# A hybrid attention and state-space trunk on one core: the rope's sums and roots in a stage of their own, token sums first, slab scaling over more steps

## The chip, the cores and the metric

The kernel runs on one core of a Trainium2 chip. The metric is the device time of one execution in microseconds (us), the median of several runs; lower is better. Engines are named as in the profile: PE is TensorE (PEld its weight loads), DVE VectorE, ACT ScalarE, POOL GpSimd, SP the queue that issues most loads.

## The reference

Two layers are applied to a sequence of 512 tokens and a context of 256, both of width 1024, in 32-bit floats. The first combines windowed attention with a bidirectional state-space scan. The second, where the change lies, is differential attention:

```python
q, k, v, g = jnp.split(h @ w_in, 4, axis=-1)      # 1024 columns each
q = rms_norm(q.reshape(bsz, length, C_HEADS, 2, HEAD_DIM), q_norm)
k = rms_norm(k.reshape(bsz, length, C_HEADS, 2, HEAD_DIM), k_norm)
...
q = apply_rope(q, cos, sin)
k_all = jnp.concatenate([ck, apply_rope(k, cos, sin)], axis=1)
...
p = jax.nn.softmax(s, axis=-1)
a = (p[:, 0] - lam * p[:, 1]).astype(v.dtype)
...
o = rms_norm(o, head_norm) * (1.0 - lambda_init)
return (o.reshape(g.shape) * jax.nn.silu(g)) @ w_out
```

The root of the norm of q and k is a factor per token and head (64 columns), so the kernel can rotate first and multiply by it last. The layer's result times a gate is added to x.

## The kernel before

**One list, five streams.** `STAGES` is a list of named stages; each engine goes through it in order and does its own part of each stage, with semaphores between engines. So the place of a stage in the list sets the order on every engine that has a part in it. `stages_layer1` writes the list of the second layer.

**Projections as seven products.** The 1024 input rows by 4096 columns are split into eight slabs of 512 columns, in the order k1, q1, v1, g1 of the first half (n = 0) and of the second (n = 1). The token tiles (128 tokens; 0 to 3 sequence, 4 and 5 context) go in pairs. Each slab and pair is multiplied by a scheme with seven products (`pr`, numbers 0 to 6, eight matmuls of 256 columns each, L1205) in place of eight. It needs sums of token blocks (`sa`, four per pair, POOL, L2156 to L2164) and sums of slab blocks (`tw`, four per slab, POOL, L2174 to L2184), which the products 1 to 4 and 6 read. Products 0, 1, 2 and 6 are copied out of PSUM by ACT (L1918), 3, 4 and 5 are added to such copies by DVE (L1713). Two banks hold all this: products 0, 2, 4 and 6 build up in one, 1 and 3 in the other, and product 5 takes the other one when DVE has done the add of product 3. Product 2 needs the copy of 0, product 3 the copy of 1.

**Norm and rope of a tile.** When the adds of a q or k tile are done, ACT squares it (`post`, L1931). In the stage `rope`, DVE sums the squares of each head (L1585), does the rotation (L1288, four times L1297, L1299; one instruction, L1285, for context tiles), waits for the root, and multiplies by it (L1598). POOL's part of the same stage is the root (`inverse_root`, L2087 and L2088) between them. The first `rope` also makes tables (`gain_tables`, L1304 and L1310) and the product that lambda needs; ACT's first copy of a product waits for the tables.

**Attention steps.** After three slabs there are 32 steps, one for each of 8 heads and 4 query tiles (step n is head n // 4, tile n % 4). A step issues the scores of both components (`sc1`, L1233), row maxima on DVE (L1617), exponentials on ACT (`exp1`, L2051), the combination on DVE (`comb1`, L1732 to L1736), and for the step before it the transposes (`ptr1`, L1246) and the product with v (`pv1`, L1256), which ACT squares (L2065) and DVE scales (L1745). The transposes of step n wait for DVE's scaling at the end of step n - 1; the scores of step n + 1 wait for the exponentials of step n. In between stand `STEP_PRODUCTS[n]` products of the remaining slabs in steps 0 to 19, and from step 20 on the first parts of the output projection (`out1a`, `out1b`, L918). `hq` and `hk` turn the next head's q and k (L935); they use one of the two banks. `hnorm` (POOL's root, then DVE L1753) stands at the end of steps 5, 9, 13 and so on; `otr` turns a finished head.

**End.** `wscale` (DVE, L1683) multiplies the two output slabs by the gate, eight row blocks each; `out1a` reads a slab only when all eight are done. The second output slab goes into the place that the last product of `g1` frees, at the end of step 19; SP issues four loads of x there first, then the slab (L839).

Of the kernel before, what the change touches and what calls it, by code (L numbers as in the profile page):

```python
# [240 lines left out]
STEP_PRODUCTS = [4, 4, 3, 4, 3, 4, 6, 4, 4, 6, 4, 4, 6, 4, 4, 6, 3, 1, 3, 3]  # L241
# [17 lines left out]

def stages_layer1():  # L260
    st = [("k1", 0, 4), ("norm", 1, NX - 1), ("k1", 0, 5)] + [("tw", 0, j) for j in range(4)]
    st += [("trn", 1, k, 0) for k in range(KD)]
    st += [("sa", 0, 0), ("sa", 0, 1), ("rope", "k1", 0, 4), ("sa", 0, 2), ("sa", 0, 3), ("rope", "k1", 0, 5)]
    st += [("sa", 1, j) for j in range(4)]
    turns = {10: ("hk", 0, 1), 13: ("hk", 0, 0), 17: ("hq", 0)}
    ropes = []
    for s in range(3):
        for j, piece in enumerate(slab_products(s)):
            if ropes and piece[-1][0] == "post" and len(ropes) >= 2:
                st.append(ropes.pop(0))  # L270
            st += piece
            if ropes and j % 3 == 2:
                st.append(ropes.pop(0))
            ropes += [("rope",) + u[1:] for u in piece if u[0] == "post" and u[1] != "g1"]
# [4 lines left out]
    assert not ropes  # L279
# [5 lines left out]
    out_turn = {11: 0, 13: 1, 15: 2, 19: 3, 23: 4, 27: 5, 31: 6}  # L285
    for _ in range(4):
        st += fill.pop(0)
    for n in range(len(work)):
# [12 lines left out]
        turned = 1  # L301
        for j, piece in enumerate(now):
            heads = [("rope",) + u[1:] for u in piece if u[0] == "post" and u[1] != "g1"]
            while heads and len(ropes) >= 2:
                st.append(ropes.pop(0))
                turned -= 1
            st += piece
            if j == 0:
                st.append(("comb1", h, t))
            elif ropes and turned > 0:  # L310
                st.append(ropes.pop(0))
                turned -= 1
            ropes += heads
        if ropes and turned > 0 and len(now) < 3:
            st.append(ropes.pop(0))
# [4 lines left out]
        st += [("wscale", m // KD, m % KD) for m in range(3 * (n - 17), 3 * (n - 16)) if 0 <= m < 2 * KD]  # L320
# [168 lines left out]
SA = ordinal(("sa",))  # L489
GATES = list(GATE)  # L490
# [30 lines left out]
def build(nc, ins, out):  # L521
# [10 lines left out]
    with ExitStack() as ctx:  # L532
# [134 lines left out]
        ss_h, rs_h = stat[:, 36:48], stat[:, 48:60]  # L667
        ss_o, rs_o = stat[:, 60:92], stat[:, 92:124]
# [607 lines left out]
        def _(dve):  # L1276
# [43 lines left out]
            for stage in STAGES:  # L1320
# [236 lines left out]
                elif kind in ("q", "rope"):  # L1557
                    if kind == "rope":
                        stage, kind, a = a, a[0], a[1:]
                    n = HEADU[stage]  # L1560
                    groups = 10 if kind == "q" else 8
                    t = a[-1]
                    if n == 0:
                        dve.wait_ge(rope_in, 16)
                        dve.wait_ge(yadd_done, len(STEPS))
                        dve.wait_ge(intra_ready, QUADS)
                        wait_done(dve, ("ga", 3, 1))
                        gain_tables(rope_t, rope_raw, qkw[:, 0:64], qkw[:, 64:128])

                        V.tensor_copy(stat[:, 186:187], ones[:, 0:1]).then_inc(pads_ready, 1)  # L1570
                    if stage == ("k1", 0, 4):
# [9 lines left out]
                    sq = (qk_sq if kind == "q" else sq1[n % 2])[:, 0:groups * HD]  # L1581
# [3 lines left out]
                    V.tensor_reduce(ss_h[:, 0:groups], sq.rearrange("p (h d) -> p h d", d=HD), AXX, ALU.add  # L1585
                                    ).then_inc(head_ss, 1)
                    if kind == "q":
                        buf, ta = qk[:, t % 2, :], rope_a
# [634 lines left out]
```

## Time and profile before

| | us |
|---|---|
| median of 3 runs (1148.59 to 1151.29) | 1150.41 |
| the profiled execution | 1146.93 |
| its span, first to last instruction | 1145.0 |
| PE busy in the span | 1078.2 |
| DVE busy | 647.6 |
| ACT busy | 366.1 |
| POOL busy | 267.5 |

The mean granted clock of PE is 0.98 of full speed. Layer 1 runs from about 672 us to the end; its first three slabs to 790, the steps with products from 790 to 1023. In a row of the timeline the bracket at the end is the time that the engine sat idle before the instruction, and what released it. Rows of one line that follow each other are merged, with their count, so a merged row's time can include short gaps.

### The profile page before, as it was taken

What the parts mean: (1) busy time and instruction counts of PE and PEld (TensorE: products, weight loads), DVE (VectorE), ACT (ScalarE), POOL (GpSimd) and SP (SyncE); (2) the same over time, 40 slices, a digit from 0 to 9 for tenths busy, and PEclk for the clock granted to TensorE, in tenths of its full rate; (3) what the DMA queues carried; (4) which work ended last, traced back from release to release, by engine and by line L of the source; (5) the groups of instructions that cost most, each with busy time, mean ns of one, the idle gap of its engine ahead of it and who ended that gap; (6) DMA issues with size and microseconds to landing.
All of it is one profiled execution on the core that took longest, in us unless ns stands there. A gap on an engine that the chain in (4) does not pass through costs nothing. (4 is left out here: it accounts for less than half of the span.)

```text
span 1145.0 us, 13240 instructions
## 1 busy us (share of the span) xinstructions
PE 1078.2 (94%) x4708; PEld 684.1 (60%) x4708; DVE 647.6 (57%) x1288; ACT 366.1 (32%) x872; POOL 267.5 (23%) x212
## 2 busy tenths in 40 slices
PE   4999999999999999999999977899999899996998
PEld 2665656565454445555444456787887678774663
DVE  0356667587636467766301256742577674466673
ACT  1522113245323345544101121112453333343450
POOL 0201000397523000000000058733225432100000
PEclk9899999999999999999999989999999999998999
DMA  9912341577560110010030122022202210221001
GB/s 354 332 16 88 135 157 37 170 264 264 205 251 0 56 56 1 1 56 1 1 128 19 50 92 74 1 73 75 74 1 74 71 40 1 75 87 61 1 1 74
DMA packets 50981, 100.63 MB, mean 88 GB/s; under 512 B 4388, under 2 KB 6309, under 8 KB 50917
## 3 DMA queue, kind: packets, MB, share of 16 engines
q1 hardware_dynamic: 44997, 88.77, 22.1%
q10 hardware_dynamic: 5664, 10.84, 2.5%
q0 software_dynamic: 256, 0.18, 0.4%
q8 instruction: 39, 0.64, 0.2%
q14 instruction: 25, 0.20, 0.1%
HBM read 93.38 MB, written 6.40 MB: 87 GB/s over the span
## 5 line engine op out<-in xcount | busy, mean ns | idle before, releaser
L918 PE MATMUL ps<-hT,ring 128*128 128x512 f32 (+1 forms) x512 | 169.8, 486 | 1.2 <-ACT pool_mem L1865 0.7
L1205 PE MATMUL ps<-ring,hT 128*128 128x256 f32 x608 | 141.8, 389 | 18.5 <-DVE pool_mem L1713 15.2
L2087 POOL TENSOR_SCALAR stat<-stat 128x8 f32<-128x8 f32 (+3 forms) x52 | 20.1, 386 | 584.4 <-ACT pool_mem L1818 208.7
L1205 PEld LDWEIGHTS ps<-ring,hT 128*128 128x128 f32 x608 | 116.1, 194 | 37.9 <-issue 20.8
L918 PEld LDWEIGHTS ps<-hT,ring 128*128 128x128 f32 x512 | 95.9, 190 | 66.3 <-issue 60.3
L1205 PE MATMUL ps<-ring,xs_all 128*128 128x256 f32 x432 | 100.2, 389 | 8.1 <-issue 5.0
L1205 PEld LDWEIGHTS ps<-ring,xs_all 128*128 128x128 f32 x432 | 83.4, 195 | 21.8 <-issue 10.3
L1106 PE MATMUL ps<-ring,hT 128*128 128x512 f32 x192 | 88.4, 594 | 0.0
L1178 PE MATMUL ps<-ring,hT 128*128 128x512 f32 x192 | 85.9, 592 | 0.0
L2088 POOL TENSOR_TENSOR stat<-stat 128x8 f32<-128x8 f32 (+3 forms) x52 | 65.8, 1266 | 4.3
L1617 DVE TENSOR_REDUCE stat<-ps 128x1 f32<-128x768 f32 x64 | 60.9, 952 | 9.8 <-PE ps L1233 9.7
L2051 ACT ACTIVATE xs_all<-ps,stat 128x768 f32<-128x768 f32 x64 | 57.4, 904 | 14.5 <-DVE stat L1618 14.1
L1403 DVE SCALAR_TENSOR_TENSOR pool_mem<-ps,halftap,pool_mem 128x254 f32<-128x254 f32 (+3 forms) x96 | 59.1, 616 | 3.4
L1178 PEld LDWEIGHTS ps<-ring,hT 128*128 128x128 f32 x192 | 35.5, 190 | 40.2 <-issue 40.2
L918 PE MATMUL ps<-ring,pool_mem 128*128 128x512 f32 x128 | 57.7, 594 | 1.1 <-ACT pool_mem L2071 0.8
L918 PE MATMUL ps<-ring,hT 128*128 128x512 f32 x128 | 56.0, 593 | 0.0
L1703 DVE TENSOR_TENSOR pool_mem<-ps,pool_mem 128x512 f32<-128x512 f32 x12 | 8.3, 692 | 84.2 <-PE ps L1178 84.2
L1256 PEld LDWEIGHTS ps<-y_all,pool_mem 128*128 128x128 f32 x384 | 48.9, 195 | 7.3 <-issue 5.0
L1106 PEld LDWEIGHTS ps<-ring,hT 128*128 128x128 f32 x192 | 33.7, 190 | 30.5 <-issue 30.5
L1598 DVE TENSOR_TENSOR pool_mem<-pool_mem,stat 128x512 f32<-128x512 f32 (+1 forms) x26 | 39.3, 1510 | 19.0 <-POOL stat L2088 18.8
L1256 PE MATMUL ps<-y_all,pool_mem 128*128 128x128 f32 x384 | 48.9, 278 | 0.0
L2137 POOL TENSOR_TENSOR pool_mem<-xs_all,dcd 128x1024 f32<-128x1024 f32 x10 | 19.0, 1902 | 118.0 <-ACT xs_all L1858 115.0
(222 smaller groups left out, 1691.3 us busy)
## 6 DMA issues: line engine op xcount, KB each, us to landing
ring<-in_mod_w_dram SPq DMA_DIRECT2D x10, 2048.0 KB, 8.7
ring<-in_od_w_in_dram SPq DMA_DIRECT2D x8, 2048.0 KB, 7.9
ring<-in_ev_w_in_dram SPq DMA_DIRECT2D x7, 2048.0 KB, 8.8
pool_mem<-la_rows_dram SPq DMA_DIRECT2D x24, 512.0 KB, 7.4
ring<-in_ev_w_out_dram SPq DMA_DIRECT2D x4, 1536.0 KB, 6.6
ring<-in_od_w_out_dram SPq DMA_DIRECT2D x2, 2048.0 KB, 10.5
ring<-in_mod_w_dram ACTq DMA_DIRECT2D x1, 2048.0 KB, 9.1
xs_all<-in_x_dram SPq DMA_DIRECT2D x4, 512.0 KB, 12.8
```

The source lines that it names most:

```text
L918: mm = pe.matmul(bank[:, 0:width], lhs_of(k), rhs_of(k), start=(k == 0), stop=(k == count - 1))
L1106: mm = pe.matmul(bank, hT[:, k, t * P:(t + 1) * P], w[:, k, :], start=(k == 0), stop=(k == KD - 1))
L1178: mm = pe.matmul(bank, src[:, t * P:(t + 1) * P], slab_ap(("out0", n, k // 6))[:, k % 6, :], start=(k == 0), stop=(k == KM - 1))
L1205: mm = pe.matmul(bank[:, 0:NSPLIT], left[:, k, :], right[:, k, :], start=(k == 0 and i in (0, 1, 5)), stop=(k == KSPLIT - 1), skip_group_c ...
L1256: mm = pe.matmul(bank[:, 2 * P:3 * P], probT1[:, j, :], v1v[:, j, h * P:(h + 1) * P], start=(j == 0), stop=(j == NT - 1))
L1403: ins_ = V.scalar_tensor_tensor(out=dst[:, lo:hi], in0=src[:, lo + j - 2:hi + j - 2], scalar=tap(j), in1=dst[:, lo:hi], op0=ALU.mult, op1= ...
L1598: V.tensor_tensor(buf.rearrange("p (h d) -> p h d", d=HD), ta[:, 0:groups * HD].rearrange("p (h d) -> p h d", d=HD), rs_h[:, 0:groups].uns ...
L1617: link(V.tensor_reduce(rmax[:, r:r + 1], pair(n)[:, 0:TOK], AXX, ALU.max))
L2051: A.activation(prob1[:, c, :], pair(n)[:, 0:TOK], ACT.Exp, bias=nmax[:, r:r + 1], scale=SCALE, accum_out=rsum[:, r:r + 1]).then_inc(prob1_ ...
L2087: link(G.tensor_scalar(dst, src, 1.0 / count, EPS, ALU.mult, ALU.add))
L2088: return G.tensor_tensor(dst, dst, neg_half[:, 0:dst.shape[1]], ALU.pow)
L2137: G.tensor_tensor(xw.rearrange("p (h d) -> p h d", h=B_HEADS), x3, ends.unsqueeze(2).to_broadcast([P, B_HEADS, HD]), ALU.mult).then_inc(xw ...
```

## The change

A stage `heads` takes the sum of squares (DVE) and the root (POOL) out of `rope`. It stands one product after the squares that it reads; the rope follows later. The sums and roots lie in a ring of eight places in `dcd`, so that several can be under way. DVE's first `heads` now does the tables and the lambda product.

In the opening, the third and fourth slab sums of k1 (`tw` 2 and 3) move behind the first token sums: `tw` 0, 1, `sa` 0, 1, `heads`, `sa` 2, `tw` 2, `sa` 3, `heads`, `tw` 3, then the second pair's `sa`. In the slabs, ropes stand after products 0 and 2 of the next pair instead of after 1 and before 5. In the steps, one rope stands after the second product and, in steps with four or more, one after the fourth. `STEP_PRODUCTS` is written anew with the same total of 80; steps 16 and 17 have one product each (3 and 1 before).

The scaling of the output slabs, three row blocks at the end of each of steps 17 to 22 before, now stands at the end of steps 17, 18, 19 (slab 0: 3, 3, 2) and 21, 22, 23 (slab 1: 3, 3, 2).

```diff
-STEP_PRODUCTS = [4, 4, 3, 4, 3, 4, 6, 4, 4, 6, 4, 4, 6, 4, 4, 6, 3, 1, 3, 3]
+STEP_PRODUCTS = [4, 5, 5, 4, 4, 3, 5, 5, 4, 5, 5, 4, 5, 5, 4, 5, 1, 1, 3, 3]
...
+def head_stages(piece, name):
+
+    return [(name,) + u[1:] for u in piece if u[0] in ("post", "k1") and u[1] != "g1"]
...
-    st = [("k1", 0, 4), ("norm", 1, NX - 1), ("k1", 0, 5)] + [("tw", 0, j) for j in range(4)]
+    st = [("k1", 0, 4), ("norm", 1, NX - 1), ("k1", 0, 5), ("tw", 0, 0), ("tw", 0, 1)]
     st += [("trn", 1, k, 0) for k in range(KD)]
-    st += [("sa", 0, 0), ("sa", 0, 1), ("rope", "k1", 0, 4), ("sa", 0, 2), ("sa", 0, 3), ("rope", "k1", 0, 5)]
+    st += [("sa", 0, 0), ("sa", 0, 1), ("heads", "k1", 0, 4), ("sa", 0, 2), ("tw", 0, 2), ("sa", 0, 3),
+           ("heads", "k1", 0, 5), ("tw", 0, 3)]
     st += [("sa", 1, j) for j in range(4)]
...
+    squares, ropes = [], [("rope", "k1", 0, 4), ("rope", "k1", 0, 5)]
     for s in range(3):
         for j, piece in enumerate(slab_products(s)):
-            if ropes and piece[-1][0] == "post" and len(ropes) >= 2:
+            st += piece
+            st += squares
+            squares = head_stages(piece, "heads")
+            if ropes and j % 7 in (0, 2):
                 st.append(ropes.pop(0))
...
+    scale_turn = {17: (0, 3), 18: (3, 6), 19: (6, 8), 21: (8, 11), 22: (11, 14), 23: (14, 16)}
...
+        waiting = ropes
+        two = len(waiting) > 1 and len(now) > 3
+        ropes = waiting[1 + two:]
         for j, piece in enumerate(now):
...
             st += piece
+            st += squares
+            squares = head_stages(piece, "heads")
+            ropes = ropes + head_stages(piece, "rope")
             if j == 0:
                 st.append(("comb1", h, t))
...
+            if j == min(1, len(now) - 1) and waiting:
+                st.append(waiting[0])
+            if j == 3 and two:
+                st.append(waiting[1])
+        st += squares
+        squares = []
...
-        st += [("wscale", m // KD, m % KD) for m in range(3 * (n - 17), 3 * (n - 16)) if 0 <= m < 2 * KD]
+        st += [("wscale", m // KD, m % KD) for m in range(*scale_turn.get(n, (0, 0)))]
...
+                elif kind == "heads":
+                    n = HEADU[a]
...
+                    if n >= NT + HEAD_RING:
+                        dve.wait_ge(qk_ready, n - HEAD_RING + 1)
+                    dve.wait_ge(head_sq, n + 1)
+                    V.tensor_reduce(ring_h[n % HEAD_RING][:, 0:8], sq1[n % 2].rearrange("p (h d) -> p h d", d=HD),
+                                    AXX, ALU.add).then_inc(head_ss, 1)
+                elif kind == "rope":
+                    n = HEADU[a]
+                    sub, t = a[0], a[2]
+                    if n > NT:
+                        dve.wait_ge(qk_ready, n)
+                    buf, w = odd_rows(*a), int(sub == "k1")
+                    ropes(buf, 8, rope_t1[:, w], qkw[:, 128 + 64 * w:192 + 64 * w], t, rope_a1, rope_b1)
+                    dve.wait_ge(head_rstd, n + 1)
+                    V.tensor_tensor(buf.rearrange("p (h d) -> p h d", d=HD),
+                                    rope_a1.rearrange("p (h d) -> p h d", d=HD),
+                                    ring_h[n % HEAD_RING][:, 8:16].unsqueeze(2).to_broadcast([P, 8, HD]), ALU.mult
+                                    ).then_inc(qk_ready, 1)
...
+                elif kind == "heads":
+                    n = HEADU[a]
+                    pool.wait_ge(head_ss, n + 1)
+                    if n >= NT + HEAD_RING:
+                        pool.wait_ge(qk_ready, n - HEAD_RING + 1)
+                    here = ring_h[n % HEAD_RING]
+                    inverse_root(here[:, 8:16], here[:, 0:8], HD).then_inc(head_rstd, 1)
```

## Rows read from the trace of the kernel before

**Rows 1.** The page, part 1: busy time, share, instructions of each engine.

```profile
PE 1078.2 (94%) x4708; PEld 684.1 (60%) x4708; DVE 647.6 (57%) x1288; ACT 366.1 (32%) x872; POOL 267.5 (23%) x212
```

**Rows 2.** PE's waits: line <- releaser: us in total, times, longest.

```profile
PE ps L1205 <- DVE pool_mem L1713: 15.2, 5, 4.8
```

**Rows 3.** PE's timeline: start, duration, engine, line, form, count, [idle before <- releaser].

```profile
692.49 5.42 PE L1205 MATMUL ps<-ring,hT 128*128 128x256 f32 x24 [2.48 <-DVE pool_mem L1713]
713.03 3.36 PE L1205 MATMUL ps<-ring,hT 128*128 128x256 f32 x8 [4.77 <-DVE pool_mem L1713]
738.35 7.42 PE L1205 MATMUL ps<-ring,hT 128*128 128x256 f32 x24 [2.96 <-DVE pool_mem L1713]
880.05 0.85 PE L1246 MATMUL ps<-consts,xs_all 128*128 128x128 f32 x6 [1.00 <-issue]
916.26 2.80 PE L1205 MATMUL ps<-ring,hT 128*128 128x256 f32 x8 [4.42 <-DVE pool_mem L1713]
925.75 5.42 PE L1205 MATMUL ps<-ring,xs_all 128*128 128x256 f32 x24 [1.79 <-DVE pool_mem L1759]
1040.15 2.93 PE L1233 MATMUL ps<-dcd,consts 64*128 64x512 f32 x8 [8.71 <-ACT xs_all L2051]
```

**Rows 4.** PE in stretches: us, busy (count), granted clock, DMA share, GB/s.

```profile
692.50:697.70 5.20, 5.20 (x24) 1.00 0.00 0
713.00:715.00 2.00, 1.97 (x5) 0.50 1.05 404
```

**Rows 5.** Timeline of all engines around steps 20 to 23.

```profile
1023.50 1.56 PE L1233 MATMUL ps<-dcd,consts 64*128 64x512 f32 x8
1026.40 3.70 PE L918 MATMUL ps<-ring,pool_mem 128*128 128x512 f32 x8 [0.30 <-DVE ring L1683]
1036.27 0.69 DVE L1683 TENSOR_TENSOR ring<-ring,pool_mem 128x512 f32<-128x512 f32 x1 [9.93 <-DMA ring<-in_od_w_out_dram]
1049.27 1.56 PE L1233 MATMUL ps<-dcd,consts 64*128 64x512 f32 x8
1056.77 1.56 PE L1233 MATMUL ps<-dcd,consts 64*128 64x512 f32 x8
```

**Rows 6.** The chain that ended last: start, us, what.

```profile
1024.07 12.18 DMA ring<-in_od_w_out_dram
```

**Rows 7.** DMA issues: count, KB each, median us to landing.

```profile
xs_all<-x_rows_dram SPq DMA_DIRECT2D x4, 512.0 KB, 5.6
```

**Rows 8.** Timelines of DVE and POOL: two ropes and a root.

```profile
709.80 2.75 DVE L1598 TENSOR_TENSOR pool_mem<-pool_mem,stat 128x512 f32<-128x512 f32 x1 [0.47 <-POOL stat L2088]
...
714.90 0.90 DVE L1297 TENSOR_TENSOR pool_mem<-pool_mem 128x128 f32<-128x128 f32 x4
715.12 1.77 POOL L2088 TENSOR_TENSOR stat<-stat 128x8 f32<-128x8 f32 x1
715.83 0.69 DVE L1299 TENSOR_TENSOR pool_mem<-pool_mem 128x512 f32<-128x512 f32 x1
```

**Rows 9.** Timelines of DVE and POOL: the gain tables beside slab sums.

```profile
673.31 6.02 DVE L1310 TENSOR_TENSOR pool_mem<-pool_mem,bc 128x64 f32<-128x64 f32 x4
675.60 3.60 DVE L1310 TENSOR_TENSOR pool_mem<-pool_mem,bc 128x64 f32<-128x64 f32 x2
675.56 2.33 POOL L2184 TENSOR_TENSOR ring<-ring 128x1024 f32<-128x1024 f32 x1
...
680.66 0.62 DVE L1310 TENSOR_TENSOR pool_mem<-pool_mem,bc 128x64 f32<-128x64 f32 x4
```

**Rows 10.** Timelines of PE, DVE and POOL: step 4, and two head norms.

```profile
830.52 1.56 PE L1233 MATMUL ps<-dcd,consts 64*128 64x512 f32 x8
836.20 1.02 DVE L1736 SCALAR_TENSOR_TENSOR xs_all<-xs_all,stat 128x768 f32<-128x768 f32 x1
...
849.79 0.20 POOL L2087 TENSOR_SCALAR stat<-stat 128x4 f32<-128x4 f32 x1
...
905.45 0.69 DVE L1753 TENSOR_TENSOR pool_mem<-pool_mem,stat 128x512 f32<-128x512 f32 x1 [0.65 <-POOL stat L2088]
```

More of the change, by code:

```diff
@@ L278, in stages_layer1 @@
                 st.append(turns[j])
-    assert not ropes
+    assert not ropes and not squares
     fill = [piece for s in range(3, len(IN_SLABS)) for piece in slab_products(s)]
@@ L300, in stages_layer1 @@
         now = [fill.pop(0) for _ in range(STEP_PRODUCTS[n])] if n < len(STEP_PRODUCTS) else [outs.pop(0)]
-        turned = 1
+        waiting = ropes
+        two = len(waiting) > 1 and len(now) > 3
+        ropes = waiting[1 + two:]
         for j, piece in enumerate(now):
[L303 to L306, printed above, removed]
             st += piece
+            st += squares
+            squares = head_stages(piece, "heads")
+            ropes = ropes + head_stages(piece, "rope")
             if j == 0:
                 st.append(("comb1", h, t))
[L310 to L315, printed above, removed]
+            if j == min(1, len(now) - 1) and waiting:
[4 more added lines that the diff above has]
+        squares = []
         if n >= 1:
@@ L489 @@
 SA = ordinal(("sa",))
+HEAD_RING = 8
 GATES = list(GATE)
@@ L667, in build @@
         ss_h, rs_h = stat[:, 36:48], stat[:, 48:60]
+        ring_h = [dcd[:, TOK + 16 * j:TOK + 16 * (j + 1)] for j in range(HEAD_RING)]
         ss_o, rs_o = stat[:, 60:92], stat[:, 92:124]
@@ L1556, in _ @@
                                            ).then_inc(done_sem(unit), 1)
[L1557 to L1571, printed above, removed]
+                elif kind == "heads":
+                    n = HEADU[a]
+                    if a == ("k1", 0, 4):
                         dve.wait_ge(rope1_in, 16)
@@ L1580, in _ @@
                         V.tensor_reduce(lam_e[:, 0:2], l4[:, :, 0, :], AXX, ALU.add).then_inc(lam_ready, 1)
-                    sq = (qk_sq if kind == "q" else sq1[n % 2])[:, 0:groups * HD]
+                        dve.wait_ge(lam_ready, 1)
+                    if n >= NT + HEAD_RING:
[15 more added lines that the diff above has]
+                                    ).then_inc(qk_ready, 1)
+                elif kind == "q":
+                    n = HEADU[stage]
+                    groups, t = 10, a[-1]
+                    if n == 0:
+                        dve.wait_ge(rope_in, 16)
+                        dve.wait_ge(yadd_done, len(STEPS))
+                        dve.wait_ge(intra_ready, QUADS)
+                        wait_done(dve, ("ga", 3, 1))
+                        gain_tables(rope_t, rope_raw, qkw[:, 0:64], qkw[:, 64:128])
+                        V.tensor_copy(stat[:, 186:187], ones[:, 0:1]).then_inc(pads_ready, 1)
                     if n >= 1:
@@ L2101, in _ @@
                             pool.dma_start(dst, src.partition_broadcast(P)).then_inc(bc_in, 16)
-                elif kind in ("q", "rope"):
-                    n = HEADU[a if kind == "rope" else stage]
-                    groups = 10 if kind == "q" else 8
+                elif kind == "q":
+                    n = HEADU[stage]
                     pool.wait_ge(head_ss, n + 1)
```

26 lines of the change are left out of this document (8 added, 18 removed).

## The prediction

> **What bounds the kernel now.** I read the page's busy times first, then TensorE's waits, its timeline through layer 1, and DVE and POOL around each gap. TensorE is busy for 94% of the span [rows 1], so a change can gain only at its gaps. The wait that leads the list is layer 1's: combination adds by DVE, L1713, 15.2 us in five [rows 2]. In the timeline these are the gaps before 692.49, 713.03, 738.35 and 916.26, and one more, 8.71 us, before 1040.15 waits for a softmax exponential [rows 3]. Each is followed by slow matmuls: the granted clock is 0.50, the lower of the two levels (1.2 GHz of 2.4), so eight matmuls after 713.03 take 3.36 us and 24 after 738.35 take 7.42; after the shorter gap at 692.49, 2.48 us, the clock stayed at 1.00 and 24 took 5.42 [rows 3, 4]. I charge 1.6 us to a gap of 2.9 us or more. A product (eight matmuls) costs 5.20 / 3 = 1.73 us at the full clock [rows 4].
>
> The profiled execution took 1146.93 us (span 1145.0 and 1.9 around it), 3.5 below the median of the runs. I work the sum on the profile and then move it to the median.
>
> **The spread scaling: a gain.** The second output slab's load is issued at 1024.07 and lands 12.18 us later, at 1036.25 [rows 6]; the first scaling of it stands in DVE's queue at the end of step 19 and starts at 1036.27, so step 20's row maximum, exponential and TensorE's next scores all wait behind it [rows 5]. The gap is 8.71, and the eight score matmuls behind it take 2.93 us instead of 1.56, which makes 10.1 [rows 3, 5]. Now this instruction stands at the end of step 21. Steps here last 7.5 us (starts at 1049.27 and 1056.77), step 20 starts at 1023.50, so DVE reaches it near 1039, after the landing [rows 5, 6]. SP's order is the same: four loads of x (5.6 us each, median [rows 7]), issued just ahead of the slab; step 20's add needs the first of them near 1030. The last two scalings stand before step 24, which reads them, as those of slab 0 do before step 20 now, where TensorE waited 0.30 us [rows 5]. So -9.8, taken as -10 us, between -8.7 and -10.1.
>
> **What bounds the moved work: two queues and a port.** A rope costs DVE three instructions like that at 715.83, 0.69 us, and a group of four, 0.90, which makes some 3.0 us; a root costs POOL some 2.3, 1.77 of it in its second instruction [rows 8]. While POOL runs a long add, DVE's instructions with two SBUF inputs stand still, and at each end of a POOL instruction just one gets in. In the gain tables four instructions that take 0.62 us together, took 6.02: the second starts at 675.60, as POOL goes from one instruction to the next at 675.56, and it and the third take 3.60 [rows 9]. A rope's multiply at 709.80, released by a root behind which POOL had a slab sum, took 2.75 us [rows 8]. Before the change POOL does roots while DVE does the rope's first instructions, and those run free (0.69 at 715.83 under the root's instruction of 715.12 [rows 8]). After the change the root is done earlier, and slab sums (2.33 us [rows 9]) fall beside the rope's six blockable instructions.
>
> The Trainium skill, SBUF — State Buffer, Who interferes with whom, says that a DVE instruction with two SBUF inputs contends with any GpSimd instruction that reads SBUF, and the later one blocks fully. Taken to the letter, the roots would block too, and by that the ten or so ropes that meet one would each cost up to 1.8 us more. The rows decide against that part: 0.69 us under a root.
>
> **Opening of layer 1** (now 672 to 744). E is the end of a pair's product 6.
> First pair: POOL now runs two slab sums, then two token sums, so products 1 and 2 start about 4 us earlier. But product 3 needs the third token sum, behind the first root. POOL reaches that root at 675.8 and waits for DVE's tables, 3 us; then root, token sum, slab sum, token sum, second root, slab sum: the second rope's multiply is blocked until 691.9 and stands before add 3. Product 5, which needs add 3's bank, starts near 693.0, now 692.49: +0.5, and +1.6 for the clock, as the gap is now 4 us.
> Second pair of k1: root (a) ends at E+2.9, the slab sum at E+5.3, root (b) at E+7.65. DVE has one or two instructions of rope (a) done when that slab sum starts, and ends rope (a) at E+7.4. Then the next two slab sums, released by products 2 and 4, run back to back from E+8.1 to E+12.9 and let one instruction of rope (b) pass between. Add 3 comes at E+14.95; product 5, ready at E+8.65, starts at E+15.5: a gap of 6.85 + 1.6. The gap at 713.03, 4.77 + 1.4, falls away: +2.3. If DVE passed freely between POOL's instructions, rope (b)'s multiply would still wait for root (b) and then for one slab sum: gap 2.5, that is -3.7.
> q1, first pair: one token sum beside rope (b), gap 1.45 (0 if it slips past). Second pair: as before, with one more token sum ahead: gap 7.85 + 1.6, at best 3.9 + 1.6, against 2.96 + 2.0 now: +4.5 or +0.5.
> Sum +10.6 with one instruction a boundary, -0.9 with free passing, about -11 with no blocking at all. The gain tables are the nearest row and show one a boundary; I take +8.
>
> **Steps 4 to 11.** Per step DVE's fixed chain is two maxima and the combination, which waits for the exponentials and ends some 6.6 us after the step's start (from 830.52 to 837.2) [rows 10].
> Step 5, the largest new wait: POOL's queue is now root, slab sum, root, and then the root for the head norm. The first root's sum follows the combination, at 8.2 us into the step; 2.3 + 2.4 + 2.3 + 1.6 put the head norm's root at 16.9. Before the change it starts right after one root, at 849.79; the later one, behind two slab sums, costs DVE 0.65 at 905.45 [rows 10]. DVE waits for it in order, with step 6's maxima behind it, whose exponentials hold ACT, whose copy of product 1 holds product 3's bank. Step 6 starts at 9.6; product 3 starts 11.8 into it instead of 6.5: +5.2, +1.6 clock; this is a queue, not a port.
> Step 7: a rope late in step 6 delays DVE's scaling of the step's attention output, for which the next transposes wait, 3.4 (1.3 without blocking). That chain shows at 880.05 now, 1.00 [rows 3]. Step 5 has 0.6 of it.
> Step 9: two ropes, two slab sums: product 5 waits 4.65 + 1.6, or nothing if free. Its head norm waits behind a root again, 5.4 us into step 10: product 1 of v1 waits 2.75.
> Sum 0.6 + 6.8 + 3.4 + 6.25 + 2.75 = 19.8 (13.5 without blocking in step 9, 11.5 without any). Gone: 1.00 + 4.42 with 1.6 for the clock + 1.79 = 8.8 at 880, 916 and 925 [rows 3]. So +11 to +2.7; I take +8, as blocking is what the tables show, less what neighbouring waits may share.
>
> **Steps 14 to 18.** One slab sum beside a combination, 0.7; steps 16 and 17 hold one product each, and DVE's gate sum, scalings and maxima there exceed TensorE's 5.8 to 6.1 us: +2.1, at best 0. I take +2.
>
> **Costed at nothing.** The longer order on SP, the ring of eight statistics and its waits (the reader eight ropes back has ended), the extra wait for the lambda sum (below 0.2 us, inside the tables' 3 us).
>
> Sum: -10 + 8 + 8 + 2 = +8 on 1146.93, that is 1155; with the median's 3.5, 1158.5.
>
> **Rivals.** A: free passing. DVE slips several instructions in at each boundary; opening -0.9, steps +2.7, late 0, scaling -9.8: -8, on the median 1142 (1135 to 1147). For it: the tables' fourth instruction ended 0.13 us after the third (679.33 and 679.20), so two short ones passed there; against: the first two, one at each end [rows 9].
> B: ropes and slab sums don't meet, and the roots' early place removes the opening's gaps: -11 + 2.7 - 9.8, on the median 1132. For it: the four gaps of [rows 3] that end with L1713 follow a rope's multiply that had waited for its root, as at 709.80 [rows 8]. Against: the tables again [rows 9].
> C: the queues cost what the scaling gains, 1148.1 to 1152.7. For it: the head norm's two waits and their clock (+9.6) with the scaling (-9.8) and an opening at its lower bound come to -1.
> That the root is no longer waited for may also not come true: in the second pairs root (b) still stands behind a slab sum; that is inside the forecast.
> Forecast (slower): 0.60; A 0.20; B 0.09; C 0.11. My steps are worked over some 150 us, so each of the sums can be off by half.
>
> The range goes from A's 1135 to 1172, the sum of all upper ends (10.6 + 11 + 2.8 - 8.7 = +15.7, 1166 on the median) with 6 us over for more gaps that slow the clock. A measurement of this kernel tells 0.2%, 2.3 us, from no change: faster 0.29, same 0.11, slower 0.60.
>
> **What would show it.** No gap over 1 us at step 21's scores (scaling right). Rope instructions of 2 us and more in pairs, ended by POOL's slab sums, and product 5 of the second pairs of k1 and q1 starting 4 us late or more (opening right). L1753 of step 5 with an idle of some 6 us released by POOL, and a gap before product 3 of step 6 (queue right). The forecast is wrong if ropes there last 3 us, or if the first head norm waits under 2 us.

## The result and the profile after

The kernel after took **1159.61 us** (median; 1157.82 to 1161.83) against 1150.24 (1148.59 to 1151.29) for the kernel before on the same chip: a ratio of 1.0084, 95% interval 1.0062 to 1.0105, so 9.4 us slower. The profiled execution took 1159.87 us, its span is 1158.0 and its mean granted clock 0.978.

The page of the kernel after, part 1, as [rows 1]:

```profile
PE 1084.6 (94%) x4708; PEld 687.0 (59%) x4708; DVE 646.7 (56%) x1288; ACT 366.1 (32%) x872; POOL 262.6 (23%) x212
```

Against [rows 1] every engine runs the same number of instructions; what changed is when. TensorE's 6.4 us more are slower matmuls (mean granted clock 0.978 here, 0.982 before). TensorE's waits (line <- releaser: us in total, times, longest) answer to [rows 2]; a line of layer 1's products that was L1205 is now L1215, the adds' L1713 is L1733.

```profile
PE ps L1215 <- DVE pool_mem L1733: 22.7, 5, 7.0
PE ps L1215 <- ACT ring L1938: 5.9, 3, 3.6
PE ps L1215 <- DVE y_all L1733: 3.1, 2, 2.6
```

TensorE's timeline of the kernel after (start, us, line, form, count, [idle before <- releaser]), which answers to [rows 3]:

```profile
690.60 7.10 PE L1215 MATMUL ps<-ring,hT 128*128 128x256 f32 x24 [3.28 <-DVE pool_mem L1733]
709.96 8.21 PE L1215 MATMUL ps<-ring,hT 128*128 128x256 f32 x24 [5.35 <-DVE pool_mem L1733]
727.57 5.42 PE L1215 MATMUL ps<-ring,hT 128*128 128x256 f32 x24 [2.50 <-DVE pool_mem L1733]
746.94 6.80 PE L1215 MATMUL ps<-ring,hT 128*128 128x256 f32 x24 [7.04 <-DVE pool_mem L1733]
763.25 7.11 PE L1215 MATMUL ps<-ring,hT 128*128 128x256 f32 x24 [2.61 <-DVE y_all L1733]
...
790.11 0.63 PE L945 MATMUL ps<-consts,pool_mem 128*128 128x128 f32 x4 [0.61 <-DVE y_all L1733]
...
878.81 3.14 PE L1215 MATMUL ps<-ring,pool_mem 128*128 128x256 f32 x8 [3.63 <-ACT ring L1938]
891.63 0.85 PE L1256 MATMUL ps<-consts,xs_all 128*128 128x128 f32 x6 [2.88 <-issue]
927.71 3.42 PE L1215 MATMUL ps<-ring,hT 128*128 128x256 f32 x8 [4.51 <-DVE pool_mem L1733]
940.78 7.10 PE L1215 MATMUL ps<-ring,xs_all 128*128 128x256 f32 x24 [2.13 <-ACT pool_mem L1938]
...
1049.69 3.70 PE L928 MATMUL ps<-ring,pool_mem 128*128 128x512 f32 x8 [0.31 <-DVE ring L1703]
```

The 8.71 us gap of [rows 3] is gone: after 1049.69 the one wait above a microsecond is 1.42 us before the last transposes, 1.43 in the kernel before. In its place stand five gaps in the opening that an add of VectorE ends, 20.8 us together, where [rows 3] has three of 10.2, and four in the steps, 13.2 us, where [rows 3] has three of 7.2. TensorE's granted clock in stretches (us, busy (count), granted clock, DMA share, GB/s), behind the gaps of 5.35, 2.50 and 2.61 us:

```profile
709.00:713.00 4.00, 3.04 (x7) 0.50 0.02 6
727.50:735.00 7.50, 7.43 (x35) 1.00 0.00 1
763.20:770.00 6.80, 6.75 (x24) 0.75 0.00 0
```

0.50 is the lower of the two levels, as in [rows 4]; the 24 matmuls after 709.96 take 8.21 us instead of 5.42.

For all comparisons I cut layer 1 at three events of TensorE: the first product of the first key slab (671.90 in the kernel after), the transposes of the first query head (790.11), and the first product on an output slab (1049.69). **Opening**, **steps** and **end** are the stretches between them and to the end of the span; ahead of the first event no two of these traces differ by more than 4 us, and that part is not the change's. Each number is the difference of two starts in one profiled execution.

| kernel | opening | steps | end | profiled run, us | median, us |
|---|---|---|---|---|---|
| before | 104.9 | 248.8 | 118.6 | 1146.93 | 1150.24 |
| after | 118.2 | 259.6 | 108.3 | 1159.87 | 1159.61 |

So the change cost 13.3 us in the opening and 10.8 in the steps, gave 10.3 at the end, and its first product starts 0.8 earlier (672.73 before): +13.0 by the two traces.

### The profile page after: what moved, and what is told of

The parts are those of the page before. It is cut to its first block and busy times, and to the rows that moved or that the text cites. A ratio compares the mean times of both kernels' runs of the same rounds, so it can differ in the third digit from the quotient of the medians.

```text
span 1158.0 us, 13225 instructions
## 1 busy us (share of the span) xinstructions
PE 1084.6 (94%) x4708; PEld 687.0 (59%) x4708; DVE 646.7 (56%) x1288; ACT 366.1 (32%) x872; POOL 262.6 (23%) x212
## 5 line engine op out<-in xcount | busy, mean ns | idle before, releaser
L1215 PE MATMUL ps<-ring,hT 128*128 128x256 f32 x608 | 147.6, 399 | 28.2 <-DVE pool_mem L1733 22.7
L1215 PEld LDWEIGHTS ps<-ring,hT 128*128 128x128 f32 x608 | 120.3, 202 | 49.6 <-issue 31.1
L2107 POOL TENSOR_SCALAR stat<-stat 128x1 f32<-128x1 f32 (+2 forms) x32 | 9.1, 284 | 493.0 <-ACT pool_mem L1838 209.5
L1215 PE MATMUL ps<-ring,xs_all 128*128 128x256 f32 x432 | 100.7, 389 | 8.6 <-ACT ring L1938 2.2
L1215 PEld LDWEIGHTS ps<-ring,xs_all 128*128 128x128 f32 x432 | 82.9, 194 | 23.0 <-issue 11.5
L1637 DVE TENSOR_REDUCE stat<-ps 128x1 f32<-128x768 f32 x64 | 60.9, 952 | 10.5 <-PE ps L1243 10.3
L1188 PEld LDWEIGHTS ps<-ring,hT 128*128 128x128 f32 x192 | 35.5, 190 | 40.2 <-issue 40.2
L928 PE MATMUL ps<-ring,pool_mem 128*128 128x512 f32 x128 | 57.8, 595 | 1.1 <-ACT pool_mem L2091 0.8
L1116 PEld LDWEIGHTS ps<-ring,hT 128*128 128x128 f32 x192 | 33.7, 190 | 30.3 <-issue 30.3
L2011 ACT COPY pool_mem<-ps 128x256 f32<-128x256 f32 (+2 forms) x48 | 26.2, 546 | 59.7 <-PE ps L1157 59.7
L1188 PE MATMUL ps<-ring,pool_mem 128*128 128x512 f32 x96 | 43.7, 593 | 0.0
## 6 DMA issues: line engine op xcount, KB each, us to landing
ring<-in_ev_w_in_dram SPq DMA_DIRECT2D x7, 2048.0 KB, 10.2
ring<-in_od_w_out_dram SPq DMA_DIRECT2D x2, 2048.0 KB, 10.4
```

The costliest lines, as they stand in the source:

```text
L928: mm = pe.matmul(bank[:, 0:width], lhs_of(k), rhs_of(k), start=(k == 0), stop=(k == count - 1))
L1116: mm = pe.matmul(bank, hT[:, k, t * P:(t + 1) * P], w[:, k, :], start=(k == 0), stop=(k == KD - 1))
L1188: mm = pe.matmul(bank, src[:, t * P:(t + 1) * P], slab_ap(("out0", n, k // 6))[:, k % 6, :], start=(k == 0), stop=(k == KM - 1))
L1215: mm = pe.matmul(bank[:, 0:NSPLIT], left[:, k, :], right[:, k, :], start=(k == 0 and i in (0, 1, 5)), stop=(k == KSPLIT - 1), skip_group_c ...
L1637: link(V.tensor_reduce(rmax[:, r:r + 1], pair(n)[:, 0:TOK], AXX, ALU.max))
L2011: A.copy(probT[:, 0:nb, i, :], pt_bank[:, 0:nb * P].rearrange("p (b t) -> p b t", b=nb)).then_inc(pt_done, 1)
```

## The experiments

The same cut of each run's trace, to which the texts below refer; "ratio" is to the kernel before on the same chip, with its 95% interval.

| run | opening | steps | end | median, us | ratio |
|---|---|---|---|---|---|
| scale_alone | 110.4 | 248.8 | 108.3 | 1138.70 | 0.9917 (0.9897 to 0.9937) |
| old_slab_sum_order | 119.6 | 257.8 | 108.3 | 1159.33 | 1.0100 (1.0079 to 1.0121) |
| fills_for_slab_sums | 100.1 | 261.0 | 108.2 | 1142.39 | 0.9949 (0.9931 to 0.9966) |
| hnorm_early | 120.1 | 255.1 | 108.9 | 1156.80 | 1.0069 (1.0042 to 1.0095) |
| after_old_shares | 118.2 | 255.7 | 108.2 | 1156.26 | 1.0063 (1.0043 to 1.0083) |
| after_sums_on_vector | 99.8 | 259.7 | 108.3 | 1141.81 | 0.9933 (0.9908 to 0.9958) |
| scale_sums_on_vector | 104.4 | 248.7 | 108.2 | 1136.83 | 0.9895 (0.9867 to 0.9923) |
| scale_all_sums_on_vector | 105.8 | 248.0 | 108.3 | 1135.60 | 0.9874 (0.9846 to 0.9901) |
| after_all_sums_on_vector | 99.9 | 255.6 | 108.3 | 1137.98 | 0.9884 (0.9848 to 0.9920) |
| after_mended | 100.9 | 257.3 | 108.8 | 1139.51 | 0.9903 (0.9879 to 0.9927) |
| split_opening_old_steps | 99.8 | 250.0 | 108.3 | **1129.62** | 0.9814 (0.9793 to 0.9835) |
| all_sums_hnorm_early | 99.8 | 247.4 | 108.8 | **1129.30** | 0.9830 (0.9813 to 0.9846) |

**1. The scalings alone.** The kernel before with one edit:

```diff
+    scale_turn = {17: (0, 3), 18: (3, 6), 19: (6, 8), 21: (8, 11), 22: (11, 14), 23: (14, 16)}
-        st += [("wscale", m // KD, m % KD) for m in range(3 * (n - 17), 3 * (n - 16)) if 0 <= m < 2 * KD]
+        st += [("wscale", m // KD, m % KD) for m in range(*scale_turn.get(n, (0, 0)))]
```

> The kernel before with the third part of the change alone: the 16 output slab scalings issued three to a step at steps 17, 18, 21, 22, two at 19 and 23, and none at 20; the head rows' stages and the order of the opening stay as before. Theory (the scalings on VectorE hold TensorE's last stretch, and the rest of the change is a loss): the 8.71 us gap of the timeline goes and with it about 10 us, 1150.2 to about 1140, and the loss of the whole kernel after is then some 19 us in the other two parts. Rival (the gap is held by the slab's DMA, and the whole change moves the time only through the head rows): no change, 1150 within 2.

Measured 1138.70, 9.8 us under the 1148.50 of the kernel before beside it. VectorE's timeline has step 21's three scalings without an idle in front of them, where [rows 5] has 9.93 us at the end of step 19:

```profile
1044.13 1.89 DVE L1684 TENSOR_TENSOR ring<-ring,pool_mem 128x512 f32<-128x512 f32 x3
```

The end is 108.3 us as in the kernel after. (Of the old scalings, 16 in all, step 22 has one, not three.) The scalings are a gain of 10, whole; the rest of the change loses some 20.

**2. The order of the first slab's sums.** In the kernel after, all four slab sums of the first slab again stand ahead of the transposes and token sums.

> The kernel after with all four slab sums of the first slab issued on GpSimd ahead of the pair's token sums, as in the kernel before. Theory (the order ahead of the first product moves it by about a microsecond and nothing behind it): the first product starts 0.5 to 1.5 us later than the 671.9 of the kernel after, the rest is unchanged, 1160 to 1161. Rival (the order is worth more, because slab sums then no longer stand beside the gain tables and the first head sums): 2 to 5 us faster, 1155 to 1158.

Measured 1159.33, ratio 1.0100 where the kernel after has 1.0084. Opening and steps are within 1.8 us of the kernel after, with opposite signs; the first product starts at 671.3, and not later than the 671.9 of the kernel after, as had been expected. This part of the change moved nothing that these runs can tell.

**3. Fills for slab sums.** Is it the port or the queue? The edit of the kernel after leaves out the eight slab sums of the second and third slab and fills a region that nothing reads in their place. The first of a slab's four is shown; the other three are replaced alike, and two waits keep the order of the fills:

```diff
+FILL = 2 * D
...
-                        last = G.tensor_tensor(b12, b12, b11, ALU.subtract)
...
+                        if s in (1, 2):
+                            last = G.memset(y_all[:, 4 * D:4 * D + FILL], 0.5)
+                        else:
+                            last = G.tensor_tensor(b12, b12, b11, ALU.subtract)
```

> The kernel after with the slab sums of the second and third slab (eight GpSimd tensor operations of 128x1024 on two inputs) replaced by eight GpSimd fills of a constant into 128x2048 of a region that nothing reads at that time; the products then use sums that were not made, so part of the computation is left out. The fills should hold GpSimd's queue about as long as the sums (about 2 us each against 2.4 to 2.8), but read nothing. Theory (a VectorE operation with two inputs in SBUF can't run beside a GpSimd operation that reads SBUF, and the opening's 13 us go there): the ropes of the opening take 0.7 to 0.9 us an operation instead of up to 5.18, the gaps of 5.35 and 7.04 us at the second pairs of the first two slabs shrink to under 2, the opening is 9 to 13 us shorter, about 1148. Rival (the roots queued on GpSimd behind the slab sums hold the ropes' last step): the gaps stay within 1 us of what they are, since the queue is as full, and the time stays at 1158 to 1160.

Measured 1142.39, 17 us less, and the opening 18 us less, more than the 9 to 13 expected. GpSimd's timeline still has a root behind a fill, and VectorE's rope instructions run beside the fills at their free length:

```profile
697.85 1.80 POOL L2204 MEMSET y_all<- 128x2048 f32 x1
699.74 0.33 POOL L2108 TENSOR_SCALAR dcd<-dcd 128x8 f32<-128x8 f32 x1
```

```profile
698.53 0.68 DVE L1299 TENSOR_TENSOR pool_mem<-pool_mem 128x512 f32<-128x512 f32 x1
699.13 0.89 DVE L1308 TENSOR_TENSOR pool_mem<-pool_mem 128x128 f32<-128x128 f32 x4
```

The groups of four in the second pair of the first query slab, first in this run:

```profile
727.18 1.96 DVE L1308 TENSOR_TENSOR pool_mem<-pool_mem 128x128 f32<-128x128 f32 x4
731.24 0.89 DVE L1308 TENSOR_TENSOR pool_mem<-pool_mem 128x128 f32<-128x128 f32 x4
```

The 1.96 lies beside a token sum, which this run still makes on GpSimd (726.65, 1.74 us). The same two groups in the kernel after, VectorE and then GpSimd:

```profile
733.62 4.12 DVE L1307 TENSOR_TENSOR pool_mem<-pool_mem 128x128 f32<-128x128 f32 x4
739.83 5.18 DVE L1307 TENSOR_TENSOR pool_mem<-pool_mem 128x128 f32<-128x128 f32 x4
```

```profile
734.79 2.39 POOL L2200 TENSOR_TENSOR ring<-ring 128x1024 f32<-128x1024 f32 x1
...
739.27 2.83 POOL L2206 TENSOR_TENSOR ring<-ring 128x1024 f32<-128x1024 f32 x1
742.25 2.40 POOL L2208 TENSOR_TENSOR ring<-ring 128x1024 f32<-128x1024 f32 x1
```

Four instructions of 0.89 us together lasted 5.18 across two slab sums. A fill holds the queue for 1.80 us rather than 2.35 to 2.8, two thirds to three quarters of a sum; that does not explain gaps that fell from 5.35 to none and from 7.04 to 0.64. What stops VectorE here is a GpSimd sum that reads SBUF; GpSimd being busy with a fill is not enough. (A fill also writes elsewhere than a sum; no run separates that from the reading.) The Trainium skill, SBUF — State Buffer, Who interferes with whom, puts the collision on instructions that use the port the two engines share; the fills and the slab sums agree with it, and the roots of [rows 8] are the exception that the rows have shown.

**4. Slab sums on VectorE.** If VectorE stands still for 2.4 us of each sum anyway, it may as well make it. The sums of the second and third slab (s = 1, 2) at the same places of the order, in VectorE's program instead of GpSimd's, with the same waits and two more that keep the sums in order across the engines:

```diff
+DVE_SUMS = (1, 2)
...
+                elif kind == "tw" and a[0] in DVE_SUMS:
...
+                        last = V.tensor_tensor(b12, b12, b11, ALU.subtract)
...
-                elif kind == "tw":
+                elif kind == "tw" and a[0] not in DVE_SUMS:
```

> The kernel after with the eight slab sums of the second and third slab issued on VectorE, at the same places of the order, instead of on GpSimd; the computation is whole. Theory (the sums on GpSimd shut VectorE out for their whole length, 2.35 us each, so VectorE loses less by doing them itself): one such sum takes VectorE about 1.3 us (twice the 0.69 of 128x512, less a little), 10 us in all for the 19 us of exclusion that go; the ropes run at 0.69 to 0.89 an operation; the opening gets 6 to 11 us shorter, 1159.6 to 1149 to 1154. Rival (VectorE is the bound of the opening by its own work, the exclusion only fills its idle time): VectorE's added 10 us appear in front of the products, 1160 to 1168.

Measured 1141.81: 18 us less than the kernel after, more than the 6 to 11 expected. The five gaps of the opening fell from 20.8 to 8.1 us, the 2.61 at the first value pair among them, and the slow clock went behind three of the four gaps that had it (5.9 us; 24 matmuls behind 689.54 still take 7.10). One sum takes VectorE half of the 2.36 to 2.47 us that it takes GpSimd (groups: busy, mean ns of one | idle before):

```profile
L1744 DVE TENSOR_TENSOR ring<-ring 128x1024 f32<-128x1024 f32 x2 | 2.4, 1215 | 0.0
L1749 DVE TENSOR_TENSOR ring<-ring 128x1024 f32<-128x1024 f32 x2 | 2.4, 1224 | 0.5 <-PE ps L1216 0.5
```

The opening is 99.8 us, as short as with fills. The order of the change is not bad in itself: with the sums out of the way its opening is 4.6 to 6 us shorter than the old order's (next runs).

**5. The same on the kernel before with spread scalings**, for eight sums and for all 28.

> The kernel before with the spread scalings and the eight slab sums of the second and third slab on VectorE. Theory: the gaps of the kernel before in the opening (2.48, 4.77, 2.97 and 3.82 us) shrink to about 1 us each and the clock they cost comes back, 5 to 8 us on top of the 10 of the scalings, 1131 to 1135. Rival (the gaps of the kernel before come from roots in line, not from the exclusion): 1138 to 1141, as with the scalings alone.

> As the run before it, with the slab sums of the second to eighth slab (28) on VectorE. Theory: in the steps GpSimd's sums shut VectorE out too (47 us of it against some 26 us of added work on VectorE), so the gaps of 4.42 and 1.79 us at steps 9 and 10 shrink and it is 1 to 4 us faster than with eight sums moved. Rival (in the steps VectorE stands on the path by its sheer work, maxima, combinations, adds): 2 to 8 us slower than with eight sums moved, the gaps of steps 5 to 16 grow.

1136.83 and 1135.60, 1.9 and 3.1 us under the scalings alone by their medians, where 5 to 8 had been expected of the first; the intervals of the three runs overlap, so the medians do not tell the three apart. In the traces the opening fell from 110.4 to 104.4 and 105.8, but the profiled execution is the longest of four for the scalings alone (1140.73) and the shortest of four for the eight sums (1132.85), so these 6 us are more than the medians bear out. The gaps shrank (4.76 to 3.49, 2.97 to 1.61, 3.82 to 2.00), not to the 1 us expected. In the steps of this order the sums on GpSimd cost nothing that shows: 248.0 against 248.7.

**6. Where the steps' 10.8 us are.** Two edits on the kernel after, each alone: the head norm behind the first product of its step, and the old numbers of products per step.

```diff
             if j == 0:
                 st.append(("comb1", h, t))
+                if n >= 5 and n % 4 == 1:
+                    st.append(("hnorm", n // 4 - 1))
...
-        if n >= 5 and n % 4 == 1:
-            st.append(("hnorm", n // 4 - 1))
```

> The kernel after, with the head norm of steps 5, 9, 13 and so on issued behind the first product of its step, where the comb stage stands, instead of at the step's end behind the head rows' sums. Theory (VectorE stands 5.05 us at the head norm of step 5 behind a root which on GpSimd stands behind two slab sums and the head rows' root; step 6's products wait for it): step 6's gap of 3.63 us, step 10's of 2.13 us and part of step 7's 2.88 us go, with the clock that they cost some 6 to 8 us, 1159.6 to 1152 to 1154. Rival (what delays steps 6 to 10 is the sum of VectorE's work beside the slab sums on GpSimd, wherever the head norm stands): within 2 us of the kernel after, and the gaps come back one product later.

> The kernel after with the numbers of products per step as in the kernel before (4, 4, 3, 4, 3, 4, 6 and so on). Theory (the 9 us lost in steps 0 to 16 come from the head norm behind a root behind slab sums and from ropes beside slab sums, not from how many products a step holds): within 3 us of the kernel after, 1157 to 1162, with gaps at other steps. Rival (the new numbers are themselves the loss): 5 to 9 us faster, 1151 to 1155, and steps 0 to 16 are as long as before.

In the traces both gave back part: the steps shrank by 4.5 and by 3.9 us. The medians are 2.8 and 3.4 us under the kernel after, with intervals that overlap its own. Of the traces, too, one is not much: four with the change's steps untouched (the kernel after and experiments 2, 3 and 4) have 257.8 to 261.0 us there. The head norm's wait of the kernel after is this one, VectorE and then GpSimd; ahead of the head norm's root stand two roots and one slab sum, not the two slab sums that the expectation names:

```profile
874.58 0.69 DVE L1773 TENSOR_TENSOR pool_mem<-pool_mem,stat 128x512 f32<-128x512 f32 x1 [5.05 <-POOL stat L2108]
```

```profile
866.93 0.20 POOL L2107 TENSOR_SCALAR dcd<-dcd 128x8 f32<-128x8 f32 x1 [17.32 <-DVE dcd L1583]
867.21 1.64 POOL L2108 TENSOR_TENSOR dcd<-dcd,stat 128x8 f32<-128x8 f32 x1
868.82 2.35 POOL L2200 TENSOR_TENSOR ring<-ring 128x1024 f32<-128x1024 f32 x1
871.25 0.20 POOL L2107 TENSOR_SCALAR dcd<-dcd 128x8 f32<-128x8 f32 x1
871.53 1.64 POOL L2108 TENSOR_TENSOR dcd<-dcd,stat 128x8 f32<-128x8 f32 x1
873.25 0.20 POOL L2107 TENSOR_SCALAR stat<-stat 128x4 f32<-128x4 f32 x1
```

With the head norm moved, VectorE comes earlier to the ropes of step 6, and there they fall beside two slab sums; VectorE, GpSimd and TensorE of that run:

```profile
876.77 2.84 DVE L1298 TENSOR_TENSOR pool_mem<-pool_mem 128x512 f32<-128x512 f32 x1
879.53 3.03 DVE L1307 TENSOR_TENSOR pool_mem<-pool_mem 128x128 f32<-128x128 f32 x4
```

```profile
876.62 2.44 POOL L2206 TENSOR_TENSOR ring<-ring 128x1024 f32<-128x1024 f32 x1 [1.50 <-PE ps L1215]
880.08 2.34 POOL L2208 TENSOR_TENSOR ring<-ring 128x1024 f32<-128x1024 f32 x1 [1.02 <-PE ps L1215]
```

```profile
884.50 3.48 PE L1215 MATMUL ps<-ring,hT 128*128 128x256 f32 x8 [4.50 <-DVE pool_mem L1733]
```

The gap of 3.63 us at step 6 became one of 4.50 two products later, as the rival said (it had said one); those of steps 7 and 10 went, as the theory said, and that of step 9 grew from 4.51 to 5.11.

With the old numbers the head norm of step 5 has no wait at all (VectorE of after_old_shares; its scaling ends right before), so this edit removes the same stall. Its gaps are others: 3.96 and 3.72 us before transposes, and one of 1.29.

```profile
865.80 0.68 DVE L1773 TENSOR_TENSOR pool_mem<-pool_mem,stat 128x512 f32<-128x512 f32 x1
```

**7. Which two of them hide each other?** On the kernel after with sums on VectorE: all 28 sums; the eight with head norm and shares mended; all 28 with the head norm mended. (The first cut of the stretch that these expectations name is the transposes of the first query head, as in the tables.)

> The kernel after with all 28 slab sums of the second to eighth slab on VectorE (the run with the eight of the opening gave 1141.8). It asks whether the 11 us by which the stretch from the second slab's end to the last output slab is longer than before (259.6 against 248.8 us) are exclusion by slab sums too. Theory that they are: the gaps of 3.63, 2.88, 4.51 and 2.13 us at steps 6, 7, 9 and 10 shrink and the stretch falls to 249 to 253 us, the time to 1131 to 1136. Rival (they come from the order: the head norm at the step's end behind a root, and ropes and combinations ahead of the adds): the gaps stay within 1 us each, the stretch stays at 256 to 261 us, the time at 1138 to 1144.

> The kernel after with the eight sums of the opening on VectorE, the head norm behind its step's first product, and the numbers of products per step as before. Theory (the losses of the steps are the head norm's wait, 4.5 us by its run's trace, and the shares, 3.9 us, and they add up): 1141.8 less 8, 1132 to 1136, the stretch from the second slab's end to the last output slab at 250 to 253 us. Rival (both remove the same stalls): less 4 to 5, 1136 to 1139, the stretch at 255.

> The kernel after with all 28 slab sums on VectorE and the head norm behind its step's first product. With the sums alone the steps' stretch (start of the second slab's last weight gain products to the first product on an output slab) is 255.6 us, 6.8 over the kernel before with spread scalings; VectorE still stands 3.63 and 3.15 us at the head norms of steps 5 and 9, in front of TensorE's gaps of 2.20 us at step 6 and 3.02 us at step 10. Theory (what is left of the steps' loss is the head norm behind a root): these two gaps and part of the 1.58 us at step 7 go, the stretch falls to 249 to 251 us, the time from 1138.0 to 1131 to 1134. Rival (the head rows' sums and ropes at their new places hold the adds and combinations anyway, as in the mended run): other gaps of 3 to 4 us take their place, the stretch stays at 254 to 257 us and the time at 1136 to 1139.

The 28 sums alone took 4.0 us off the steps (259.6 to 255.6), between what theory and rival had said; VectorE still stood at the two head norms, now behind roots alone (us in total, times, longest):

```profile
DVE pool_mem L1792 <- POOL stat L2127: 6.8, 2, 3.6
```

Head norm and shares mended, with the steps' slab sums on GpSimd, took off 2.3, less than either edit alone: the rival's case, and further than it said. Its gaps before transposes are those of the old numbers alone (3.97 and 3.75 us, and one of 1.30), so with these numbers the head norm's place changed nothing that shows. 28 sums and the head norm together took off **12.2 us**, 259.6 to 247.4, where alone they give 4.0 and 4.5: in this run all that the change lost in the steps came back. Apart from one of 1.79 us, which the kernel after has too (at 1003.50), TensorE's gaps there are (compare the four of the kernel after above):

```profile
860.88 1.96 PE L1216 MATMUL ps<-ring,hT 128*128 128x256 f32 x8 [1.34 <-DVE pool_mem L1734]
867.26 0.84 PE L1257 MATMUL ps<-consts,xs_all 128*128 128x128 f32 x6 [1.58 <-issue]
900.77 2.56 PE L1216 MATMUL ps<-ring,hT 128*128 128x256 f32 x8 [1.94 <-DVE pool_mem L1734]
```

So the steps' loss is one VectorE queue held by two things, one behind the other: the head norm's wait for a root, and ropes beside slab sums. Take one away and the queue runs sooner into the other. The 12.2 us, and the 12.5 by the medians (1141.81 with eight sums moved to 1129.30), are clear of the 3 us by which equal steps differ; the single effects of 2.3 to 4.5 us hardly are, so their sizes are rough. (Moving the sums does two things at once, it ends the exclusion and clears GpSimd's queue ahead of the roots; the 3.63 us that remain at the head norm of step 5, where it was 5.05, are the part that the queue of sums was not.)

**8. A kernel that beats both.** The opening of the change, the steps of the kernel before (a head's sum, root and rope directly behind each other at the old places, old numbers of products), spread scalings, eight sums on VectorE.

> The kernel after with the slab sums of the second and third slab on VectorE and with the steps as in the kernel before: its numbers of products, and each head rows' sum, root and rope one behind the other at the places where the kernel before had its ropes; the opening keeps the stage of its own. The opening should take the 99.8 us that it takes in the kernel after with these sums on VectorE, the steps the 248.8 us of the kernel before with the spread scalings: 1141.8 less 11, about 1131 (1127 to 1134), some 5 us under the best so far. Rival (the opening's gain is given back at the steps' start, since the third and fourth slab then arrive late): 1135 to 1138.

Measured 1129.62, ratio 0.9814: the opening and the steps came out as added up (99.8 and 250.0, for 99.8 and 248.8). all_sums_hnorm_early, which keeps the change's steps, is its equal at 1129.30; these runs don't tell the two apart.

## Why the prediction held, and where its terms were off

The forecast (slower, 1155 on the profile, 1158.5 on the median) came out: +13.0 us by the traces, +9.4 by the medians. Rival C, that the queues cost what the scaling gains (up to 1152.7), is ruled out by the 1159.61.

**Scalings, -9.8:** measured -10.3 as part of the change and -9.8 alone. The instruction that waited for the slab at the end of step 19 no longer waits at all.

**Opening, taken +8, worked out +10.6:** measured +13.3. (The five terms as written, 0.5, 1.6, 2.3, 1.45 and 4.5, add up to 10.4.) The mechanism is shown by experiments 3 and 4, and rivals A and B fall by it. Gap by gap the working gave 4, 6.85, 1.45 and 7.85 us; measured are 3.28, 5.35, 2.50 and 7.04. Four gaps are within 1.5 us; the step that failed is the count: a fifth gap, 2.61 us at the first value pair, was in no term, because I ended the stretch with the query slab while its ropes still ran. And the clock cost 1.4 to 2.8 us a gap by the 24 matmuls behind it (6.80 to 8.21 against 5.42), once after a gap of 2.61, where I charged 1.6 from 2.9 us up. The discount from 10.6 to 8, for instructions that might slip past, was not borne out: 4.12 and 5.18 us for a group of four fits one instruction or two a boundary, as in the tables of [rows 9].

But the trace of before was one sample. Its opening took 104.9 us, and the same order took 110.4 in scale_alone. Of these 5.5 us, 1.7 are the clock: the 24 matmuls behind the same gap of 2.48 took 7.10 us there, 5.42 in [rows 3].

```profile
691.23 7.10 PE L1206 MATMUL ps<-ring,hT 128*128 128x256 f32 x24 [2.48 <-DVE pool_mem L1714]
```

The other 3.7 lie behind the gap before 738.35 and come in with one instruction. In the kernel before (VectorE, GpSimd) the rope's multiply comes 1.18 us ahead of a slab sum that still waits for TensorE:

```profile
742.63 0.69 DVE L1598 TENSOR_TENSOR pool_mem<-pool_mem,stat 128x512 f32<-128x512 f32 x1 [0.46 <-POOL stat L2088]
```

```profile
743.81 2.37 POOL L2184 TENSOR_TENSOR ring<-ring 128x1024 f32<-128x1024 f32 x1 [1.29 <-PE ps L1205]
```

In scale_alone (VectorE, GpSimd, TensorE) the sum is 0.14 us ahead, the multiply takes 2.75, and TensorE has a gap that [rows 3] lacks:

```profile
743.18 2.75 DVE L1599 TENSOR_TENSOR pool_mem<-pool_mem,stat 128x512 f32<-128x512 f32 x1 [0.46 <-POOL stat L2089]
```

```profile
743.04 2.33 POOL L2185 TENSOR_TENSOR ring<-ring 128x1024 f32<-128x1024 f32 x1
```

```profile
746.41 2.94 PE L1206 MATMUL ps<-ring,hT 128*128 128x256 f32 x8 [3.82 <-DVE pool_mem L1714]
```

The sum waits for a matmul product behind the gap of 2.96 us; these matmuls had a granted clock of 0.70 in the kernel before (738.30 to 742.00) and 1.00 in scale_alone (738.80 to 742.50), and there the sum came sooner.

Against that execution the opening lost 7.8 us; but that execution lies 2.0 above its kernel's median (1140.73 against 1138.70), as the profile of before lies below its own. So part of the 3.5 us by which the profile of before lay under its median is probably this one collision, which I had added as a constant; that was argued from two traces, no run isolates it. My sum was 5 short of the two traces and the constant added 3.5 where the profile of after lies on its median (1159.87 and 1159.61): two errors that cancelled, so that a forecast 1.1 us off the median was partly luck. By the medians, a loss of 8 was forecast and 9.4 measured.

**Steps 4 to 11, +8 (worked out +11), and late, +2:** measured together +10.8. Cut at the starts of step 12 (934.16 before, 960.43 after), with 1.73 us for each of the three products more that the new numbers have done by then, it is +8.6 up to step 11 and +2.2 behind, near the +8 and +2 taken. Step 6, product 3: 3.63 us for 5.2; step 7: 2.88 for 3.4; step 9: 4.51 for 4.65; step 10: 2.13 for 2.75; the head norm of step 5 waited 5.05 for some 6. All are there, each somewhat smaller. What the sum left out shows only in experiment 7: I called step 6 a queue and step 9 the port, and added them. The head norm and the slab sums are worth some 4.5 and 4.0 us alone and 12.2 together, so single repairs look like small ones.

**Costed at nothing:** the ring of eight statistics shows no wait in any trace; no run isolates the longer order on SP or the wait for the lambda sum. The order of the first slab's sums, part of the opening's first pair (+0.5 us and 1.6 for the clock), is worth nothing that can be told (experiment 2).

## What to carry to other kernels

Before moving two-input VectorE work, list the GpSimd instructions that read SBUF in the same stretch: here a 2.35 us sum on GpSimd was no free offload but cost VectorE up to its whole length, and the same sum took VectorE 1.22. When a reordering loses, look at what it newly lies beside before undoing it: this opening became the fastest of all once eight sums had changed engines. And when two repairs give little each, run them together before dropping them.

## What the runs showed of the hardware

GpSimd fills of 128x2048 (1.80 us) left VectorE's two-input instructions at 0.68 us beside them. Beside sums of 128x1024 an instruction of 0.69 us took up to 2.84 and four of together 0.89 up to 5.18. So it is not enough that GpSimd runs. That it reads SBUF is not enough either, as the roots of [rows 8] show; from what size of a read on VectorE stops, no run here tells.

The exclusion works the other way too. In after_sums_on_vector a slab sum on VectorE (694.54) held up the first instruction of a root on GpSimd, 0.20 us when VectorE is idle (871.25 in the kernel after), to 1.10; VectorE, then GpSimd:

```profile
694.54 1.22 DVE L1744 TENSOR_TENSOR ring<-ring 128x1024 f32<-128x1024 f32 x1
```

```profile
694.72 1.10 POOL L2126 TENSOR_SCALAR dcd<-dcd 128x8 f32<-128x8 f32 x1 [0.62 <-DVE dcd L1584]
```

And the opening of one and the same order took 104.9 and 110.4 us in two executions, 3.7 of it behind 1.3 us in the arrival of one slab sum and 1.7 from the clock, so a single profile of such a stretch carries an uncertainty of that size.
